# Block one of a two-block transformer in three passes (one tile, one, two) in place of two halves

**Profile.** How to read it: one execution, slowest core, us unless ns; L and a number is a source line. 1 busy time by engine, 2 the same in 40 slices (tenths; PEclk the granted TensorE clock), 3 DMA queues, 4 the chain that set the end, 5 groups by cost and what they waited for, 6 DMA issues and landing times. The chain is left out here.

```text
span 2788.7 us, 28171 instructions
## 1 busy us (share of the span) xinstructions
PE 2337.1 (84%) x9768; PEld 1658.0 (59%) x9768; DVE 1754.9 (63%) x3620; ACT 574.5 (21%) x1560; POOL 1197.9 (43%) x1058
## 2 busy tenths in 40 slices
PE   7997989987873886989788794487679799999988
PEld 6856878774663554878455473244366455547665
DVE  3304511148999998577778878978877777721510
ACT  4412220021232222000111211231223211112321
POOL 0000000002688778567655577677565666600000
PEclk9997989999996898999999897698787899999999
DMA  4322044335999999999997899999999899962376
GB/s 156 147 97 89 31 166 151 121 144 231 352 414 360 392 404 390 418 415 418 417 387 264 331 349 409 365 373 403 364 415 372 336 418 412 414 249 110 133 278 242
DMA packets 173228, 832.05 MB, mean 298 GB/s; under 512 B 20880, under 2 KB 21136, under 8 KB 156192
## 3 DMA queue, kind: packets, MB, share of 16 engines
q0 software_dynamic: 147456, 536.94, 49.5%
q1 hardware_dynamic: 25632, 293.33, 26.4%
HBM read 828.09 MB, written 2.10 MB: 298 GB/s over the span
## 5 line engine op out<-in xcount | busy, mean ns | idle before, releaser
L1197 POOL DMA_INDIRECT expert_rows<-in_peer_u,chosen x512 | 640.5, 1251 | 979.9 <-DVE chosen L1768 660.9
L1197 POOL DMA_INDIRECT expert_rows<-in_peer_v,chosen x512 | 554.1, 1082 | 259.4 <-issue 137.5
L1271 DVE SCALAR_TENSOR_TENSOR expert_rows<-expert_rows,u 128x1024 f32<-128x1024 f32 x512 | 605.2, 1223 | 85.0 <-DMA expert_rows<-in_peer_u,chosen 73.4
L1281 DVE SCALAR_TENSOR_TENSOR h<-expert_rows,expert_coef,h 128x1024 f32<-128x1024 f32 x194 | 250.0, 1289 | 38.6 <-DMA expert_rows<-in_peer_v,chosen 34.2
L1281 DVE SCALAR_TENSOR_TENSOR u<-expert_rows,expert_coef,u 128x1024 f32<-128x1024 f32 x190 | 245.0, 1289 | 37.1 <-DMA expert_rows<-in_peer_v,chosen 34.9
L1231 PE MATMUL expert_sum<-expert_rows,expert_diag 128*128 128x512 f32 x496 | 239.0, 628 | 24.7 <-ACT expert_diag L1218 17.3
L2910 PE MATMUL mlp_up<-mlp_xT,mlp_slab 128*128 128x384 f32 (+1 forms) x1024 | 226.9, 384 | 4.0 <-DMA mlp_slab<-in_w_up 3.2
L2901 PE MATMUL mlp_down<-mlp_slab,upT 128*128 128x512 f32 x512 | 222.2, 592 | 0.0
L2910 PEld LDWEIGHTS mlp_up<-mlp_xT,mlp_slab 128*128 128x128 f32 x1024 | 157.5, 194 | 76.2 <-issue 9.3
L1394 PE MATMUL mix_product<-uT,mix_slab 128*128 128x258 f32 (+1 forms) x768 | 175.2, 392 | 12.9 <-DVE u L1485 5.4
L1394 PEld LDWEIGHTS mix_product<-uT,mix_slab 128*128 128x128 f32 x768 | 150.8, 197 | 36.9 <-issue 5.8
(11 more groups left out here) (547 smaller groups left out, 3382.8 us busy)
## 6 DMA issues: line engine op xcount, KB each, us to landing
in_slab<-in_w_in SPq DMA_DIRECT2D x22, 2048.0 KB, 11.0
expert_rows<-in_w_in SPq DMA_DIRECT2D x21, 2048.0 KB, 7.6
mix_slab<-in_w_in SPq DMA_DIRECT2D x16, 2048.0 KB, 10.6
mlp_slab<-in_w_up SPq DMA_DIRECT2D x16, 2048.0 KB, 10.1
mlp_slab<-in_w_down SPq DMA_DIRECT2D x16, 2048.0 KB, 9.0
mix_slab<-in_ssd_w_out SPq DMA_DIRECT2D x8, 2048.0 KB, 9.4
out_slab<-in_w_out SPq DMA_DIRECT2D x6, 2048.0 KB, 9.3
mix_slab<-in_sc_w_out SPq DMA_DIRECT2D x4, 2048.0 KB, 9.6
```

What stands on the lines that cost most here:

```text
L1197: pool.indirect_dma_start(out=self.row(n), out_offset=None, in_=self.tables[0 if dot else 1], in_offset=bass.IndirectOffsetOnAxis(ap=picks ...
L1271: dve.scalar_tensor_tensor(self.row(n), self.row(n), 1.0, u, ALU.mult, ALU.mult, accum_out=dot).then_inc(self.rows_used, 1)
L1281: dve.scalar_tensor_tensor(o, self.row(n), coef, o, ALU.mult, ALU.add).then_inc(self.rows_used, 1)
```

**Old kernel.**

| what | before |
|---|---|
| time, median of 3 | 2796.5 us |
| the profiled execution's own time | 2790.4 us |
| its span | 2788.7 us |
| TensorE / VectorE / ScalarE / GpSimd busy | 2337.1 / 1754.9 / 574.5 / 1197.9 us |
| moved by the transfers | 832.05 MB, mean 298 GB/s |
| of that, gathers (queue 0) | 536.94 MB |

**Task.**

```python
def first_block(x, meta_tokens, ...):                 # 16 meta tokens + 512 tokens, D = 1024
    u = rmsnorm(h, ln_mix[l]) * valid
    proj = u @ w_in[l]
    z, xs, bs, cs, dt, sb, sc, sx, gates = jnp.split(proj, split_idx, axis=-1)
    y_ssd = ssd_branch(z, xs, bs, cs, dt, ...)        # 4-tap conv, SiLU, chunked scan, group norm, @ w_out
    y_sc = shortconv_branch(sb, sc, sx, ...)          # (sb * conv3(sc * sx)) @ sc_w_out
    g = jax.nn.sigmoid(gates.astype(jnp.float32))
    merged = (g[..., :D_MODEL] * y_ssd + g[..., D_MODEL:] * y_sc).astype(x.dtype)
    h = h + merged @ w_o[l]
    u = rmsnorm(h, ln_ffn[l]) * valid
    ff = peer_ffn(u, ...)
    h = h + ff
...
def peer_ffn(h, w_q, sub_keys, expert_u, expert_v):   # per token: 8 heads x top 16 of 16384 experts
    ...
    u = expert_u[eidx]                                # 128 rows of 1024 floats a token
    v = expert_v[eidx]                                # and 128 more
    act = jax.nn.gelu(jnp.einsum('td,thkd->thk', xb, u).astype(jnp.float32), approximate=False)
    return jnp.einsum('thk,thkd->td', (g * act).astype(v.dtype), v)
```

**Patch.** Block one runs as three passes: tile 0, tile 1, and tiles 2 and 3 together. Every pass loads all of the stages' weight slabs. Tile 0's 256 units begin in the second pass, which takes 40, 32, 56, 6 and 24 of them in its five stages (158: all 128 dots, and 30 sums); the third pass takes the other 98 and tile 1's 256. All units of the second pass are VectorE's; fewer of the later sums than before go to TensorE in the last pass (the lists below). The gates' matmuls of the first tiles, which stood in the scan, are done in `merge` as in the second half. The one-tile stages use tiles 128 wide where the two-tile ones have 256.

```diff
-PLAN_ONE = (128, 128, 150, 8)
-SETS_S, SETS_Q, SETS_F, SETS_J = 5, 8, 16, 3
-CHOICES = ((0, 0, 4), (0, 4, 8), (1, 0, 8))
+Part = namedtuple("Part", "first T M A")
+PARTS = (Part(0, 1, META, 0), Part(1, 1, 0, META + P), Part(2, 2, 0, META + 2 * P))
+PLAN_TILE = (40, 32, 56, 6, 24)
+PLAN_ONE = (70, 56, 128, 8)
+SETS_S, SETS_Q, SETS_F, SETS_J = 5, 4, 16, 3
+CHOICES = (((0, 0, 4), (0, 4, 8)), ((0, 0, 4), (0, 4, 8)), ((0, 0, 4), (0, 4, 8), (1, 0, 8)))
...
+                gates = [tiles_of(z[:], W)[:, i * KD:(i + 1) * KD, :] for i in range(2)]
...
-        block_one(0, [free[:, i * 512:(i + 1) * 512] for i in range(7)], spare, None, ())
-        bg.start(0, u[0], part_h[0], chosen[0], weight[0], chosen_ready)
-        block_one(1, [uT[:, i, 0:META + TOK - SC_TAPS + 1] for i in range(7)],
-                  (part_h[1], tiles_of(u1[:])), bg, PLAN_ONE + (UNITS,))
-        bg.start(1, u1, part_h[1], chosen1, weight1, chosen_ready)
+        own = [[x[0][:, i:i + 1, :] for x in (u, chosen, weight)] for i in range(TT)]
+        short = tiles_of(u1[:, 0:1, :], P)
+        block_one(0, [free[:, i * 512:(i + 1) * 512] for i in range(7)], spare, None, (), False, *own[0], short)
+        bg.start(0, own[0][0], part_h[0][:, 0:1, :], *own[0][1:], chosen_ready)
+        block_one(1, [part_h[1][:, 1, i * 144:(i + 1) * 144] for i in range(7)],
+                  (part_h[1][:, 0:1, :], tiles_of(u1[:, 1:2, :], P)), bg, PLAN_TILE, False, *own[1], short)
+        bg.start(1, own[1][0], part_h[0][:, 1:2, :], *own[1][1:], chosen_ready)
+        block_one(2, [uT[:, i, 0:META + TOK - SC_TAPS + 1] for i in range(7)],
+                  (part_h[1], tiles_of(u1[:], TOK)), bg, PLAN_ONE + (4 * SLOTS,), True, u1[:], chosen1[:], weight1[:],
+                  tiles_of(u1[:], TOK))
+        bg.start(2, u1, part_h[1], chosen1, weight1, chosen_ready)
...
     IN_SCAN, IN_SEARCH = (1, 3, 6), (1, 3, 6)
-    SEARCH, PAIRS = sum(PLAN_ONE) + SETS_F, sum(PLAN_ONE) + SETS_F + 16 * SETS_J
+    BEGUN = sum(PLAN_TILE)
+    SEARCH, PAIRS = BEGUN + sum(PLAN_ONE) + SETS_F, BEGUN + sum(PLAN_ONE) + SETS_F + 16 * SETS_J
...
-        self.tensor_units = [n for n in range(SLOTS, 2 * SLOTS) if n % 8 in self.IN_SCAN]
+        self.tensor_units = [n for n in range(self.BEGUN + PLAN_ONE[0], 2 * SLOTS) if n % 8 in self.IN_SCAN]
...
-                if q < N and gating:
-                    pe.wait_ge(gate_in[q // 4 % 2], 16 * (q // 8 + 1))
-                    if q:
-                        pe.wait_ge(gate_used, q)
-                    for k in range(KD):
-                        ins = pe.matmul(gate_bank, gate_slab[q // 4 % 2][:, k, q % 4 * P:(q % 4 + 1) * P],
-                                        uT[:, k, M:M + TOK], start=k == 0, stop=k == KD - 1)
-                    ins.then_inc(gate_done, 1)
...
-        own_gates = half == 1
-        sources = [w_in[in_slab(O_G) + s] for s in range(4)] if own_gates else []
+        sources = [w_in[in_slab(O_G) + s] for s in range(4)]
         for s in range(2):
...
-BG_MERGE = (54, 6, 6, 6, 4, 4)
+BG_MERGE = ((10, 3, 3, 2, 2, 1), (54, 6, 6, 6, 4, 4))
...
             if bg:
-                bg.use(dve, SETS_F)
+                bg.use(dve, SETS_F if sums else 2)
...
                     if bg:
-                        bg.use(dve, SETS_J)
+                        bg.use(dve, SETS_J if sums else 1)
```

More of the change, by code:

```diff
@@ L399, in _program, with block_one @@
         weight = [sbuf(first, "weight", [P, TT, SLOTS]), weight1]
-        carry = sbuf(first, "conv_carry", [P, 4 * KD, CONV_TAPS - 1])
-        tiles_of = lambda x: x.rearrange("p m (a b) -> p (m a) b", b=TOK)
+        carry = [sbuf(first, "conv_carry", [P, 4 * KD, CONV_TAPS - 1])[:],
+                 chosen1[:, 0, 0:4 * KD * (CONV_TAPS - 1)].bitcast(F32).rearrange("p (n a) -> p n a", a=CONV_TAPS - 1)]
+        tiles_of = lambda x, width: x.rearrange("p m (a b) -> p (m a) b", b=width)
         second = ExitStack()
         choice = []
-        def block_one(half, buffers, lend, bg, plans):
-            M = 0 if half else META
+        def block_one(turn, buffers, lend, bg, plans, sums, u, chosen, weight, short):
+            part = PARTS[turn]
+            M, T, W = part.M, part.T, part.T * P
             plans = iter(plans)
+            tokens = h[:, part.first:part.first + T, :]
             def plan():
@@ L436, in block_one @@
                     project(frame, slab_loader, ident, uT, z, xs, xs_meta, bt, bt_meta, bf, cf, dt,
-                            conv, carry, buffers, half, bg, (small_in, 16 * SMALL_LOADS),
-                            None if half else (spare_slabs[2:4], [f[2] for f in in_first]), *choice[1:])
+                            conv, carry[turn - 1] if turn else None, carry[turn] if turn < 2 else None,
+                            buffers, part, bg, (small_in, 16 * SMALL_LOADS),
+                            None if turn else (spare_slabs[2:4], [f[2] for f in in_first]), *choice[1:])
                     end_stage()
@@ L441, in block_one @@
                     scan(frame, (ident, identb, upper, ones, hidden, eps),
-                         z, xs, xs_meta, bt, bt_meta, bf, cf, dt, state, small.head_rows, half, bg,
-                         None if half else (uT, gates, lend[6:8]))
+                         z, xs, xs_meta, bt, bt_meta, bf, cf, dt, state, small.head_rows, part, bg, sums)
                     end_stage()
-                    if half:
+                    if turn == 2:
                         second.close()
                 with ExitStack() as mixed:
-                    yT = sbuf(mixed, "yT", [P, INNER // P, TOK])
+                    yT = (choice[0][:, 0:INNER // P * W].rearrange("p (k n) -> p k n", n=W) if turn == 1
+                          else sbuf(mixed, "yT", [P, INNER // P, W])[:])
                     plan()
-                    merge(frame, ident, uT, z, yT, gates, tiles_of(u1[:]), part_h[half], small, half, bg)
+                    merge(frame, ident, uT, z, yT, gates, short, tokens, small, part, bg, sums)
                     end_stage()
-            if half == 0:
+            if turn == 0:
                 choice.append(second.enter_context(nc.sbuf_tensor("choice", [P, TT * INNER + GROUPS * TOK], F32,
@@ L455, in block_one @@
             with ExitStack() as ctx:
-                xT = uT[:, :, 0:TOK] if half else sbuf(ctx, "ffn_uT", [P, KD, TOK])
+                xT = uT[:, :, 0:W]
                 slab = lend[4:6] or [sbuf(ctx, f"q_slab{i}", [P, KD, SLAB])[:] for i in range(2)]
                 plan()
-                keys, keys_in = sbuf(ctx, "keys", [P, 2 * PH, P]), sem("keys_in", keep=True)
-                first = [(keys[:], t["peer_sub_keys"], keys_in)]
+                keys = (sbuf(ctx, "keys", [P, 2 * PH, P])[:] if turn == 2
+                        else part_h[1].rearrange("p m (a b) -> p (m a) b", b=P))
+                keys_in = sem("keys_in", keep=True)
+                first = [(keys, t["peer_sub_keys"], keys_in)]
                 first += first_slabs("q", slab, t["peer_w_q"])
-                norm_turn("ffn_", part_h[half], None, xT, 0, row_gain_dram=t["ln_ffn"], keep=u[half], bg=bg, ahead=first)
+                norm_turn("ffn_", tokens, None, xT, 0, row_gain_dram=t["ln_ffn"], keep=u, bg=bg, ahead=first)
                 end_stage()
                 plan()
-                choice.extend(route(
-                    frame, slab_loader, ident, xT, slab, chosen[half], weight[half], state if half else choice[0],
-                    small.count, bg, [f[2] for f in first[1:]], chosen_ready, keys, keys_in))
+                choice[1:] = route(
+                    frame, slab_loader, ident, xT, slab, chosen, weight, state if turn == 2 else choice[0],
+                    small.count, turn, bg, sums, [f[2] for f in first[1:]], chosen_ready, keys, keys_in)
                 end_stage()
@@ L604, with project @@
 Coming = namedtuple("Coming", "x room gain xT slab landed rest rest_in")
-def project(frame, slab_loader, ident, uT, z, xs, xs_meta, bt, bt_meta, bf, cf, dt, constants, carry,
-            buffers, half, bg, constants_in, loaded=None, choice_exp=None, choice_made=None):
+def project(frame, slab_loader, ident, uT, z, xs, xs_meta, bt, bt_meta, bf, cf, dt, constants, old_carry,
+            new_carry, buffers, part, bg, constants_in, loaded=None, choice_exp=None, choice_made=None):
     nc, t, sem, sbuf, psum, block, enter, leave, leave_sync = frame
-    M = 0 if half else META
-    W = M + TOK
-    A = META + TOK if half else 0
+    T, M, A = part.T, part.M, part.A
+    W = M + T * P
+    later = part.first > 0
     CONV = 4 * KD
@@ L637, in project @@
         TURNED = 3 * KD
-        Z_TILES = INNER // SLAB * TT
-        z_slab, conv_slab = (0, 2) if half else (CONV // 8, 0)
-        z_product, conv_product = (0, 2 * Z_TILES) if half else (CONV, 0)
+        Z_TILES = INNER // SLAB * T
+        Z_SIGNS = 4 // T
+        z_slab, conv_slab = (0, 2) if later else (CONV // 8, 0)
```

(135 more changed lines are left out.)

175 lines of the change are left out of this document (82 added, 93 removed).

**Predicted.** From 760 us on, VectorE and the transfers were taken to bind together. The first two passes end 205 us later, less 150 us saved in the last pass: about 50 us slower, 2845 us, range 2755 to 2905.

**Effect.** Change in run time: +4.5%.

The changed kernel takes 2926.52 us (median of 8 runs) against 2798.49 us for the kernel before on the same chip (also 8): 1.0452 times as long, 95% interval 1.043 to 1.0475, so 128 us slower. The profiled execution has a span of 2924.7 us.

What follows compares the result with a forecast made beforehand.

Steps and rivals of the forecast that it cites:

- products with tokens as the moving side: One-tile passes: matmuls with tokens as the moving side halve, while every slab is loaded once more.
- Step that failed first: Last pass: 158 units fewer save 207 us of transfers but less of VectorE's time; taken as 150 us.
- Step that failed second: First two passes: 370 and 470 us, ending at 862 us instead of 657, so 205 us later.
- slab loads and chains that do not halve: One-tile passes: 34 slabs loaded again, 178 us at 400 GB/s; with chains, 370 us without units, not half of 635.
- the split itself: First two tiles: two passes of 370 us without units for the half's 635, an allowance of 105 us.
- VectorE's 205 us of units: Second pass: VectorE's unit work only half hidden, so the pass takes about 470 us.
- the forecast of 55 us: Whole kernel: first two passes 205 us later, less 150 us from the last pass; stated as about 50 us slower.
- The way I saw to the other side: Second pass hides nearly all units, takes 400 us; last pass saves 200; about 2730 us. Chance of faster: 0.30.

**Why the prediction was right in direction and wrong in size.**

I predicted 2845 us, in a range of 2755 to 2905; it is 2926.5. That the kernel gets slower was forecast, and by the terms that the runs show: two passes that take longer than one half, and a last pass that gives back too little. Both were mis-sized, to the same side.

**The main cause of the slowdown is the split into one-tile passes itself.** With three passes but no unit moved into the second, the kernel took 2934.5 us against 2799.3 before (1.0462 to 1.0521 times as long), and its first two passes 763 us against 634 for the two tiles together: 129 us, as much as the whole loss. A pass of one tile without units takes 373 to 390 us, not 317. TensorE's idle time does not halve at all (140 us in the two passes against 56 in the half). Half of these 84 us are waits for weight slabs, 59 us against 18: every slab is loaded for one tile only, feeds half the columns and is used up before the next one is there. Another 17 are the first products of the scan, the merge and the norm, which come 7 to 10 us late for one tile as for two, and 15 are waits inside the scan, which the gates' products had filled before. TensorE's busy time does not quite halve either (623 us against 578). The products with tokens as the moving side, which I had let halve, take 432 us against 409, since an instruction on 128 columns takes 0.114 us where one on 256 takes 0.217; some stages run at a lower granted clock (0.73 in a one-tile scan; the two-tile scan has 0.81 without the gates' products and 0.88 with them); and the lookup keys are turned in each pass. The gates' products, which the scan's waits had partly hidden, are a smaller part: moved into the merge alone, in the kernel before, they cost 22 us.

**The early start brought next to nothing, because a unit costs about the same early as late.** The 158 moved units made the second pass 112 us longer (373 to 485) and the last one 102 us shorter up to its norm (724 to 622). With 79 moved it was 51 and 56. The kernel took 2934.5, 2923.5 and 2926.5 us with 0, 79 and 158 of them moved.

**Step that failed first: the last pass would give back 150 us.** It gave 97 up to its norm (719 to 622). I had taken VectorE and the transfers to bind throughout that pass, from a stretch in its projection and early scan where VectorE was busy 230 of 240 us, and priced 158 units by them. It binds by stages. In the projection 58 units and one tile's choice left, which freed 81 us of VectorE (243.5 to 162.8), but the stage shrank by 45: at its end TensorE had waited 47 us for VectorE and now waits 7, and TensorE's own 180 us did not change. In the scan 72 units left and 48 us were saved. In the merge 22 left and 4 us were saved: TensorE is busy 263 of 289 us there, and with no unit at all the merge still takes 268.

**Step that failed second: the two passes would take 370 and 470 us.** They took 390 and 485, so 241 us more than the two-tile half and not 205. The reason given (slab loads and chains that do not halve) was the right one. For the split itself I had allowed 105 us (two passes of 370 for 635), and it was 129. That about half of VectorE's 205 us of units would show in the second pass was nearly right: 112 us did.

So the forecast of 55 us (205 less 150) became 144 (241 less 97) up to the last pass's norm; behind it the changed kernel is 8 us shorter, and the whole spans differ by 136.

**The way I saw to the other side** needed the second pass to hide nearly all its units under slab products, in 400 us. Every stage hid a part of them, none nearly all: at 1.3 us of VectorE a unit, the projection's 40 units are 52 us and cost 39, the scan's 32 are 42 and cost 25, the merge's 56 are 73 and cost 30, the norm's and routing's 30 are 39 and cost 18. In the projection the units stand in VectorE's order among the convolution's operations, and TensorE waits 17 us for tiles behind them; it had no such wait in the pass without units.

**What to carry to other kernels.**

Before a stage is cut in half to start background work sooner, add up what in it does not halve: the waits at each stage's start, the loads that feed it, and products that a neighbouring stage was hiding. Here that was 129 us, and a run with the split alone, no work moved, shows it. And price moved work by the stages it leaves and enters, with each stage's own floor. The Trainium skill, Perfetto Trace Analysis, section Optimization Strategy, says that where the most contended engine changes over time, interleaving the regimes may help. It fits the two-tile merge of this kernel, where 150 units cost 21 us, and not the two-tile scan, where 128 cost 90; in the one-tile merge 56 cost 30. Putting more of the moved units into the merges was not run.

**What the runs showed that I had not expected.**

In the second pass, which does one tile, the more TensorE waits, the less clock it is granted: the rows show 0.92 of full speed without units, 0.88 with 79 and 0.82 with 158 of them, and TensorE's busy time for the same 2188 instructions is 304.0, 314.6 and 338.4 us. So by these rows 34 of the 112 us that the 158 units cost there are slower products, and the rest waits. The Trainium skill, TensorE: Matmul & The Clock Gate, section Part 1: The HAM clock gate, says that a gate lets TensorE run at 1.2 or at 2.4 GHz by how busy the engine has been. The rows agree as far as they show a lower clock where the busy share is lower: in the scan of that pass 0.72 with TensorE busy 39 of 70 us, and without units 0.84 with 31 of 45.
